# A decoder block on eight cores: the input tiles move from SyncE's DMA queue to ScalarE's

## The chip, the cores and the metric

One Trainium2 chip; the kernel runs on 8 of its cores at once, each with its own 64 of the 512 tokens. The metric is the device time in microseconds (us) of the slowest core. Engines: PE is TensorE (matmuls), DVE is VectorE, ACT is ScalarE, POOL is GpSimd, SP is SyncE, which here only issues DMAs. A name with a q (SPq, ACTq) is that engine's sequencer, where DMAs are issued. A DMA's bytes travel in packets over 16 DMA engines that all queues share; the profile calls SP's queue q1, ACT's q10 and POOL's q0.

## The reference

All in float32, one layer, sequence 512, model width 2048. Cut to what matters:

```python
h = rms_norm(x, norm_mix_pre)
z = h @ w_in                      # q | k | v | u | gate_attn | gate_ssm
o_attn = sliding_window_gqa_sinks(rope(q), rope(k), v, sinks)      # window 128
o_ssm = s5_mixer(u, lam_re, lam_im, log_dt, b, c, d_skip, w_glu)   # complex scan over all tokens
mixed = (sigmoid(gate_attn) * (o_attn @ w_branch[:1024])
         + sigmoid(gate_ssm) * (o_ssm @ w_branch[1024:])) @ w_out
x = x + rms_norm(mixed, norm_mix_post)
h2 = rms_norm(x, norm_mlp_pre)
x = x + rms_norm(relu(h2 @ w_up) ** 2 @ w_down, norm_mlp_post)
```

The scan needs u of every earlier token, so each core computes u for its whole window of 512 tokens, and the rest only for its own 64.

## The kernel before

**Weights.** All weight matrices stand in DRAM as one stream of 218 units of 1 MB (`wstream`, 128 rows of 8 KB each), in the order in which PE uses them. SP issues them one after the other into a ring in SBUF (`RAW`): 12 slots at first, 4 more once the space of h is free. `unit(n)` (L355) waits on `sub_done` until PE has finished the unit that held the slot, so units 0 to 11 wait for nothing, and unit 12 waits for unit 0, 13 for 1, 14 for 2. Unit 0 goes as two halves of 512 KB. PE takes the units strictly in order (loop at L1190), and between them, at fixed unit numbers, does the small matmuls of the other stages.

**Input.** x, transposed, is 16 tiles of 128 rows by 512 tokens (256 KB each). The first two tiles go alone and the other 14 in pairs, 7 DMAs of 512 KB made of 2 KB rows. In the kernel before SP issues them between the first weight units, on one queue, in the order of use (L365 to L379); x_landed[k] tells of pair k. ACT first issues `gain` and the state parameters on its own queue (L526, L527). Then per tile it squares x for the norm's statistics (L532, L542) and scales x by the gain in place (L534, L545), which makes h; the scale 1/rms is applied after the matmuls. POOL adds the squares pair by pair into `XSUM` (L410 to L421), and after the fourth pair issues the load of `BBAR`.

**First units.** Units 0 to 3 hold, for 4 tiles of h each, the weights of u (two blocks of 128 channels, all 512 tokens) and of k and v (`window_half`, L1001). It waits for each tile of h. After unit 2 PE waits until all eight pairs of squares are added and sums them over the rows by a matmul with ones (L1196 to L1198); only then comes unit 3. From unit 4 on come the blocks of q, the gates, and three more stretches of u.

**What follows.** When unit 3 is done, ACT copies u out and DVE scales it. SP, after unit 16 of the stream (which waits for PE's unit 4), stores it to DRAM (L385), waits, and loads it again in another layout (L392). After unit 9 PE multiplies it by the block weights (`block_inputs`, L1130, matmuls at L1125). POOL prepares those block weights (powers, L430; products with b, L464 to L469), which it starts only after its adding loop. Later stretches repeat this three more times; then come attention's output, the gated unit, w_out, w_up and w_down.

Of the kernel before, what the change touches and what calls it, by code (L numbers as in the profile page):

```python
# [36 lines left out]
KT = D // P  # L37
# [8 lines left out]
ONCE = ONCE_AT[-1]  # L46
# [140 lines left out]
def build(nc, wstream, xT, x_own, gains, params, b_rows, c_pad, consts, out):  # L187
# [4 lines left out]
    def at(name, shape, kib, dt=F32):  # L192

        return nc.alloc_sbuf_tensor_at(name, [P] + shape, dt, offset=base + int(kib * 1024))
# [4 lines left out]
    XT = at("x", [KT, T], 96)  # L199
# [50 lines left out]
    CONSTS = at("consts_in", [ONCE], 202)  # L250
# [14 lines left out]
    with ExitStack() as ctx:  # L265
# [3 lines left out]
        def sem(name):  # L269
            return ctx.enter_context(nc.semaphore(name))  # L270
# [6 lines left out]
        x_landed = [sem(f"x_landed{k}") for k in range(8)]  # L277
        x_first_landed, sq_first = sem("x_first_landed"), sem("sq_first")
        gain_landed, consts_landed, par_landed, b_landed = (
            sem("gain_landed"), sem("consts_landed"), sem("par_landed"), sem("b_landed"))  # L280
# [41 lines left out]
        def job_bank(j):  # L322
            return main[:, 2 + j % 2]
# [11 lines left out]
        def blk4(b):  # L335
            return slice(4 * b, 4 * b + 4)
# [16 lines left out]
        @block.sync  # L353
        def _(sp):
            def unit(n):  # L355
                if BEFORE[n] is not None:
                    sp.wait_ge(sub_done, 2 * BEFORE[n] + 2)
                if n < N_UNIT - 1:
                    sp.dma_start(RAW[:, SLOT[n]], wstream[n].rearrange("p (h m) -> p h m", h=2)).then_inc(raw_landed[SLOT[n]], 16)
                else:  # L360
                    for h in range(2):
                        sp.dma_start(RAW[:, SLOT[n], h], wstream[n, :, HALF * h:HALF * h + HALF]
                                     ).then_inc((first_half_landed, raw_landed[SLOT[n]])[h], 16)

            def window_tiles(k):  # L365

                sp.dma_start(XT[:, 2 * k:2 * k + 2], xT[2 * k:2 * k + 2].rearrange("k p t -> p k t")).then_inc(x_landed[k], 16)

            sp.dma_start(XT[:, 0], xT[0]).then_inc(x_first_landed, 16)
            sp.dma_start(RAW[:, 0, 0], wstream[0, :, 0:HALF]).then_inc(first_half_landed, 16)  # L370
            sp.dma_start(XT[:, 1], xT[1]).then_inc(x_landed[0], 16)
            window_tiles(1)
            sp.dma_start(RAW[:, 0, 1], wstream[0, :, HALF:]).then_inc(raw_landed[0], 16)
            for k in range(2, 8):
                window_tiles(k)
                if k % 2:
                    unit(k // 2)
                if k == 3:
                    sp.dma_start(CONSTS[:], consts[:, 0:ONCE]).then_inc(consts_landed, 16)  # L379
            for n in range(4, N_UNIT):  # L380
                unit(n)
                if n in STORE_AFTER:
                    p = STORE_AFTER.index(n)
                    sp.wait_ge(u_scaled, p + 1)
                    sp.dma_start(u_dram[2 * p:2 * p + 2].rearrange("a i c g k -> (c g) (a i) k"),  # L385
                                 UST[:].rearrange("p a (i k) -> p (a i) k", i=L)).then_inc(u_stored, 16)
                if n in LOAD_AFTER:
                    p = LOAD_AFTER.index(n)
                    sp.wait_ge(u_stored, 16 * (p + 1))
                    if p:  # L390
                        sp.wait_ge(v_done, p)
                    sp.dma_start(UG[:].rearrange("p (a g) k -> p a (g k)", a=2),  # L392
                                 u_dram[2 * p:2 * p + 2].rearrange("a i c g k -> (i c) a (g k)")).then_inc(ug_landed, 16)
            for i in range(4):
                sp.wait_ge(y_out_ready, i + 1)
                sp.dma_start(out[:, blk4(i)], ZG[:, blk4(i)]).then_inc(out_stored, 16)
            sp.wait_ge(out_stored, 64)
# [84 lines left out]
        def _(act):  # L482
# [36 lines left out]
            def evacuate(j):  # L519
# [3 lines left out]
                    act.wait_ge(merged, j - 2)  # L523
                copy(ZS[:, j % 2], job_bank(j)).then_inc(block_read, 1)

            act.dma_start(GAIN[:], gains.rearrange("p (a k) -> p a k", a=4)).then_inc(gain_landed, 16)  # L526
            act.dma_start(A3[:], params).then_inc(par_landed, 16)  # L527
            act.wait_ge(ones_set, 1)
            nc.scalar.activation(ZS[:, 0, 0:1], ONES[:, 0:1], ACT.Square)
            act.wait_ge(gain_landed, 16)  # L530
# [20 lines left out]
            def heads(j):  # L551

                kind, b, _, _ = JOBS[j]
                if kind == "glu" and b >= 2:
                    act.wait_ge(merged, j)
                    nc.scalar.activation(SG[:, blk4(b - 2)], job_side(j), ACT.Sigmoid).then_inc(turned_read[j % 2], 1)
# [29 lines left out]
            for n in range(2, N_UNIT):  # L586
# [18 lines left out]
                if n - 1 in V_AT:  # L605
                    p = V_AT.index(n - 1)
# [8 lines left out]
                if n - 1 in TI_AT:  # L615
                    p = TI_AT.index(n - 1)
# [15 lines left out]
                if n in C_AT:  # L632
                    p = C_AT.index(n)
# [34 lines left out]
                if n - 1 in Y_AT:  # L668
                    p = Y_AT.index(n - 1)
# [15 lines left out]
        def _(v):  # L685
# [82 lines left out]
            def first_work(j):  # L768

                kind, b, _, _ = JOBS[j]  # L770
                if kind == "glu" and b >= 2:
                    return
# [585 lines left out]
```

## Time and profile before

| | |
|---|---|
| time, median of 2 runs | 776.25 us (773.06 to 779.45) |
| the profiled execution, slowest core | 773.06 us |
| its span, first to last instruction (core 3) | 771.0 us (the eight cores: 760.5 to 771.0) |
| PE busy | 594.4 us, 77% of the span |
| DVE, ACT, POOL busy | 192.6, 100.9, 109.0 us |
| moved by DMA | 241.30 MB, a mean of 313 GB/s |
| SP's queue | 92.9% of 16 DMA engines' time |
| ACT's and POOL's queues | 1.0% and 0.4% |
| chain that ended last | DMA 61%, PE 34%, DVE 2%, ACT 1% |

How to read it: the kernel has two parts. In the first 356 us PE runs through the stages of the mixing layer and is busy nearly all the time; in the rest it waits for the weight stream. A busy PE is not always PE at its peak, since the ends of matmuls are modelled. Engines off the chain may idle at no cost.

### The profile page before, as it was taken

To read this page: it belongs to the slowest core of one execution; us is meant where nothing else is said; L and a number is where in the kernel's file an instruction comes from. 1 tells how busy PE (TensorE), PEld (TensorE's weight loads), DVE (VectorE), ACT (ScalarE), POOL (GpSimd) and SP (SyncE) were. 2 spreads that over 40 slices of the span, in tenths; PEclk is the share of its full clock that TensorE was granted. 3 is DMA by queue.
4 is the path that set the end of the run, shared out by engine and by line. 5 is a ranking of instruction groups with operands and counts; after the bars stand their busy time and mean duration, and the time that the engine had idled before them with its cause. 6 is when DMAs were issued, how large, how long until landed. Compare 5 with 4: busy or idle time off the path is not lost.

```text
span 771.0 us, 8567 instructions; the slowest of 8 cores (760.5 to 771.0 us)
## 1 busy us (share of the span) xinstructions
PE 594.4 (77%) x3542; PEld 244.3 (32%) x3542; DVE 192.6 (25%) x453; ACT 100.9 (13%) x195; POOL 109.0 (14%) x158
## 2 busy tenths in 40 slices
PE   8999799999999669997866666766665666666665
PEld 5554444444443334433322222222221111111112
DVE  5950089179285190103200000000000000000003
ACT  5510121320331122102100000000000000000002
POOL 3779433006004000000000000000000000000000
PEclk9999899999999878999999999999999999999998
DMA  8999799669989999999999999999999999999991
GB/s 240 329 337 312 224 286 303 227 213 299 325 309 314 318 339 337 343 331 337 344 335 340 343 337 343 345 332 339 340 341 338 328 338 342 343 338 329 340 316 45
DMA packets 47061, 241.30 MB, mean 313 GB/s; under 512 B 13616, under 2 KB 15152, under 8 KB 19376
## 3 DMA queue, kind: packets, MB, share of 16 engines
q1 hardware_dynamic: 43936, 237.80, 92.9%
q10 hardware_dynamic: 2800, 1.92, 1.0%
q0 software_dynamic: 288, 1.05, 0.4%
q8 instruction: 28, 0.46, 0.2%
q14 instruction: 9, 0.07, 0.0%
HBM read 237.86 MB, written 2.88 MB: 312 GB/s over the span
## 4 chain that ended last, share of the span: by engine, by line
DMA 61%; PE 34%; DVE 2%; ACT 1%; issue 1%; SPq 0%; ACTq 0%; DVEq 0%
DMA w_raw<-wstream 52%; PE main L1020 14%; PE main L1013 14%; DMA u_scratch<-u_stage 7%; PE side L1125 3%; DMA u_by_block<-u_scratch 2%; PE side L1027 1%; PE side L1153 0%; PE side L1150 0%; PE side L1115 0%; PE side L1163 0%; ACT L671 0%; DVE chain_tmp L910 0%; DVE chain_tmp L908 0%; PE side L1182 0%
## 5 line engine op out<-in xcount | busy, mean ns | idle before, releaser
L1020 PE MATMUL main<-w_raw,h_own 128*64 128x512 f32 x832 | 201.2, 608 | 64.8 <-DMA w_raw<-wstream 58.9
L1020 PE MATMUL main<-w_raw,relu_squared 128*64 128x512 f32 x512 | 124.0, 604 | 77.4 <-DMA w_raw<-wstream 77.4
L1013 PE MATMUL main<-h,w_raw 128*128 128x512 f32 (+1 forms) x320 | 127.0, 553 | 2.1 <-DMA w_raw<-wstream 1.9
L1020 PEld LDWEIGHTS main<-w_raw,h_own 128*64 128x64 f32 x832 | 57.4, 138 | 174.7 <-issue 151.3
L1020 PEld LDWEIGHTS main<-w_raw,relu_squared 128*64 128x64 f32 x512 | 32.7, 136 | 167.1 <-DMA w_raw<-wstream 96.2
L483 ACT ACTIVATE product_stage<-main 128x512 f32<-128x512 f32 x46 | 27.5, 597 | 444.1 <-PE main L1020 440.9
L1013 PEld LDWEIGHTS main<-h,w_raw 128*128 128x128 f32 x320 | 59.1, 193 | 70.4 <-issue 64.7
L852 DVE TENSOR_TENSOR out_by_gain<-side,gain 128x256 f32<-128x256 f32 x8 | 3.4, 420 | 221.3 <-ACT out_squares L571 221.3
L479 POOL TENSOR_TENSOR relu_squared<-relu 128x256 f32<-128x256 f32 x16 | 9.8, 612 | 311.9 <-DVE relu L798 311.9
L798 DVE SCALAR_TENSOR_TENSOR relu<-side,stats 128x256 f32<-128x256 f32 x16 | 6.8, 425 | 181.3 <-PE side L1027 181.3
L1027 PEld LDWEIGHTS side<-consts_in,product_stage 128*64 128x64 f32 x736 | 30.4, 140 | 27.5 <-issue 21.7
L1027 PE MATMUL side<-consts_in,product_stage 128*64 128x64 f32 x736 | 30.1, 224 | 2.8 <-ACT product_stage L483 2.8
L1020 PE MATMUL main<-w_raw,mixed 128*64 128x512 f32 x128 | 28.1, 594 | 0.8 <-ACT product_stage L483 0.7
L464 POOL TENSOR_TENSOR powers_by_b<-b_bar,powers 128x512 f32<-128x512 f32 x8 | 9.2, 1154 | 119.8 <-PE side L1115 119.7
L1125 PE MATMUL side<-u_by_block,block_weights 128*64 128x64 f32 x256 | 11.5, 269 | 9.7 <-DMA u_by_block<-u_scratch 9.7
L1020 PE MATMUL main<-w_raw,o_attn 128*64 128x512 f32 x64 | 18.0, 689 | 0.0
L881 DVE TENSOR_TENSOR chain_tmp<-block_states,powers 128x896 f32<-128x896 f32 x8 | 13.8, 1719 | 14.9 <-ACT own_block_states L483 14.8
L1020 PE MATMUL main<-w_raw,y_gelu 128*64 128x512 f32 x64 | 16.0, 639 | 0.5 <-issue 0.5
L910 DVE TENSOR_TENSOR chain_tmp<-chain_tmp,own_states 128x128 f32<-128x128 f32 x32 | 15.5, 483 | 1.1
L483 ACT ACTIVATE block_weights<-side 128x512 f32<-128x512 f32 x16 | 8.7, 593 | 51.8 <-PE side L1115 32.5
L954 DVE TENSOR_SCALAR c_padded<-c_padded 128x256 f32<-128x256 f32 x4 | 1.2, 291 | 56.8 <-DMA c_padded<-c_pad 56.8
L908 DVE TENSOR_TENSOR chain_tmp<-own_states,powers 128x128 f32<-128x128 f32 x28 | 14.7, 525 | 0.8
(189 smaller groups left out, 437.8 us busy)
## 6 DMA issues: line engine op xcount, KB each, us to landing
w_raw<-wstream SPq DMA_DIRECT2D x216, 1024.0 KB, 33.0
x<-x_t SPq DMA_DIRECT2D x7, 512.0 KB, 16.7
w_raw<-wstream SPq DMA_DIRECT2D x4, 512.0 KB, 19.4
u_scratch<-u_stage SPq DMA_DIRECT2D x4, 512.0 KB, 14.5
u_by_block<-u_scratch SPq DMA_DIRECT2D x4, 512.0 KB, 9.7
c_padded<-c_pad ACTq DMA_DIRECT2D x4, 256.0 KB, 12.4
x<-x_t SPq DMA_DIRECT2D x2, 256.0 KB, 5.2
b_bar<-b_rows POOLq DMA_DIRECT2D x1, 512.0 KB, 8.6
```

Source lines behind the costliest of these rows:

```text
L464: tt(AB[:, :, 0], xr, pr, ALU.mult)
L479: tt(AP[:, blk4(b)], T32[:, b % 2], T32[:, b % 2], ALU.mult).then_inc(ap_ready, 1)
L483: copy = lambda o, x, **kw: nc.scalar.activation(o, x, ACT.Copy, **kw)
L798: stt(out=T32[:, b % 2], in0=x, scalar=0.0, in1=across(STAT[:, 2], 4), op0=ALU.max, op1=ALU.mult).then_inc(read, 1)
L852: tt(ZG[:, blk4(i)], side[:, i, 0:4 * OWN].rearrange("p (m t) -> p m t", m=4), by_tile(GAIN[:, 1 + 2 * turn_no, blk4(i)]), ALU.mult).then_ ...
L881: link(tt(t, VP[:], powers(s, slice(9, 17), 2 * CHUNKS), ALU.mult))
L908: tt(t1, src, power(0, k, [PAIR_TILES, 2, n]), ALU.mult)
L910: link(tt(t1, t1, dst, ALU.add))
L1013: ins = mm(banks[m], w[:, c], H[:, k] if tokens is None else by_slot(H[:, k])[:, :, tokens], start=a and not (one_bank and m == 1), stop=z)
L1020: ins = mm(bank[OWN * i:OWN * i + OWN], x[:, k0 + i], w[:, BLK * i:BLK * i + BLK], start=first, stop=last)
L1027: ins = mm(to[f, m // 2], stage[:, 64 * m:64 * m + 64], TWICE[:], start=True, stop=True)
L1125: ins = mm(side[64 * g:64 * g + 64, 2 + c, (2 * q + r) * tokens:(2 * q + r + 1) * tokens], TT[0:rows, c, q, r, 64 * g:64 * g + 64], x[0:ro ...
```

## The change

SP no longer issues x. It issues weights from its first instruction: the two halves of unit 0, unit 1, the constants, units 2 and 3, and then the same loop as before. ACT issues all tiles of x on its queue, before its first computation: tile 0, `gain`, tile 1, the parameters, and the 7 pairs, 11 DMAs in a row. Waits, semaphores, sizes and all other instructions stay.

```diff
-            def window_tiles(k):
-
-                sp.dma_start(XT[:, 2 * k:2 * k + 2], xT[2 * k:2 * k + 2].rearrange("k p t -> p k t")).then_inc(x_landed[k], 16)
-
-            sp.dma_start(XT[:, 0], xT[0]).then_inc(x_first_landed, 16)
             sp.dma_start(RAW[:, 0, 0], wstream[0, :, 0:HALF]).then_inc(first_half_landed, 16)
-            sp.dma_start(XT[:, 1], xT[1]).then_inc(x_landed[0], 16)
-            window_tiles(1)
             sp.dma_start(RAW[:, 0, 1], wstream[0, :, HALF:]).then_inc(raw_landed[0], 16)
-            for k in range(2, 8):
-                window_tiles(k)
-                if k % 2:
-                    unit(k // 2)
-                if k == 3:
-                    sp.dma_start(CONSTS[:], consts[:, 0:ONCE]).then_inc(consts_landed, 16)
+            unit(1)
+            sp.dma_start(CONSTS[:], consts[:, 0:ONCE]).then_inc(consts_landed, 16)
+            unit(2)
+            unit(3)
             for n in range(4, N_UNIT):
                 unit(n)
...
+            act.dma_start(XT[:, 0], xT[0]).then_inc(x_first_landed, 16)
             act.dma_start(GAIN[:], gains.rearrange("p (a k) -> p a k", a=4)).then_inc(gain_landed, 16)
+            act.dma_start(XT[:, 1], xT[1]).then_inc(x_landed[0], 16)
             act.dma_start(A3[:], params).then_inc(par_landed, 16)
+            for k in range(1, KT // 2):
+                act.dma_start(XT[:, 2 * k:2 * k + 2], xT[2 * k:2 * k + 2].rearrange("k p t -> p k t")).then_inc(x_landed[k], 16)
             act.wait_ge(ones_set, 1)
```

## Rows read from the trace of the kernel before

**Rows 1.** The page, part 2: DMA engines' busy tenths, 40 slices of 19.3 us.
```profile
DMA  8999799669989999999999999999999999999991
```

**Rows 2.** Windows: us, then busy per engine (instructions), PEclk, DMA share, GB/s.
```profile
80.00:90.00 10.00, 5.95 (x86) 4.25 (x84) 0.00 (x0) 2.29 (x7) 5.90 (x6) 0.66 0.88 237
...
160.00:170.00 10.00, 10.00 (x52) 4.48 (x52) 9.52 (x25) 1.64 (x5) 0.00 (x0) 1.00 0.43 161
170.00:225.00 55.00, 52.71 (x374) 24.76 (x370) 38.15 (x93) 12.97 (x30) 13.84 (x12) 0.97 0.99 318
...
356.00:756.00 400.00, 257.16 (x1332) 82.75 (x1328) 17.37 (x37) 15.76 (x28) 9.79 (x16) 0.99 0.99 335
```

**Rows 3.** Waits, of PE in 85 to 140 us and of SP: total, times, longest.
```profile
PE side L1125 <- DMA u_by_block<-u_scratch: 3.0, 1, 3.0
...
SPq L359 <- PE main L1020: 422.5, 160, 12.0
```

**Rows 4.** Timeline of PE: start, duration, what, count [idle before, releaser].
```profile
7.49 30.61 PE L1013 MATMUL main<-h,w_raw 128*128 128x512 f32 x96 [1.90 <-DMA w_raw<-wstream]
38.08 1.10 PE L1198 MATMUL side<-square_sum,ones 128*128 128x512 f32 x2
39.02 9.63 PE L1013 MATMUL main<-h,w_raw 128*128 128x512 f32 x32
...
84.88 3.68 PE L1125 MATMUL side<-u_by_block,block_weights 128*64 128x64 f32 x64 [3.05 <-DMA u_by_block<-u_scratch]
...
150.24 2.08 PE L1125 MATMUL side<-u_by_block,block_weights 128*64 128x64 f32 x64
```

**Rows 5.** The view of line L367, the seven pairs of x: issues, landing.
```profile
L367 SPq DMA_DIRECT2D x<-x_t x7: 432/888/5037, 2.1 to 10.3; - x7
...
DMA to landing us min/median/max: 7.4/16.7/22.7
```

**Rows 6.** Timeline of ACT: first square, and square of a later pair.
```profile
4.59 0.63 ACT L532 ACTIVATE x_squares<-x 128x512 f32<-128x512 f32 x1 [1.40 <-DMA gain<-gains]
...
33.09 1.04 ACT L542 ACTIVATE x_squares<-x 128x1024 f32<-128x1024 f32 x1
```

**Rows 7.** Timeline of POOL: the last two additions of squares.
```profile
34.66 1.60 POOL L416 TENSOR_TENSOR x_squares<-x_squares 128x512 f32<-128x512 f32 x1
36.34 1.60 POOL L417 TENSOR_TENSOR square_sum<-square_sum,x_squares 128x512 f32<-128x512 f32 x1
```

**Rows 8.** Queues in 85 to 88 us: packets, MB, share of 16 engines.
```profile
q1 hardware_dynamic: 82, 0.63, 70.5%
q10 hardware_dynamic: 82, 0.15, 20.6%
```

**Rows 9.** Queues in 275 to 280 us.
```profile
q1 hardware_dynamic: 200, 1.45, 82.6%
q10 hardware_dynamic: 202, 0.21, 13.2%
```

**Rows 10.** Queues in 26 to 28 us.
```profile
q0 software_dynamic: 99, 0.39, 61.9%
q1 hardware_dynamic: 116, 0.23, 38.0%
```

**Rows 11.** Queues in 12 to 14 us.
```profile
q1 hardware_dynamic: 330, 0.66, 105.1%
```

**Rows 12.** Queues in 143 to 144 us.
```profile
q1 hardware_dynamic: 27, 0.18, 56.2%
q10 hardware_dynamic: 168, 0.16, 53.6%
```

**Rows 13.** Timeline of SP: its first issue and its fourteenth.
```profile
0.75 0.38 SPq L369 DMA_DIRECT2D x<-x_t  x1
...
10.26 5.04 SPq L367 DMA_DIRECT2D x<-x_t  x1
```

**Rows 14.** DMA issues in 3.08 to 3.12 us: KB each, us to landing.
```profile
x<-x_t SPq DMA_DIRECT2D x1, 512.0 KB, 11.5
```

## The prediction

> **What bounds the kernel now.** I read the page's slices and a table of windows first, then the waits, then the timelines of the first 90 us. DMA is busy nine tenths or more almost everywhere, but not in slices 5, 8 and 9 [rows 1]. The windows say why: in 160 to 170 us PE is busy all the time and DMA at 0.43, so the weight ring is full there and SP can only issue when PE frees a slot; SP's waits on PE are 422.5 us [rows 2, 3]. From 170 us on DMA is at 0.99 up to 756 us, at 318 to 335 GB/s [rows 2]. So the end is set thus: while the ring is full, PE's place in the stream sets how far the weights can have come, and what is left then takes its bandwidth time. A delay of PE up to about 165 us is therefore a delay of the end, unless PE idles there and can catch up. It hardly does: between 48.6 us, where unit 3 ends, and 225 us its one long wait is 3.05 us for u_by_block [rows 3, 4].
>
> What sets PE's place early is x. Unit 3 starts after the statistics matmul (38.08 us, 1.10), which needs the squares of all tiles [rows 4]. The last pair of x is issued at 10.3 us and lands 22.7 us later, at 33.0 [rows 5]; ACT squares it (1.04) and POOL adds it in two operations, to 37.94 us [rows 6, 7]. PE comes to that matmul at 38.08, so x is as late as it may be already. Unit 3 then takes 9.63 us, to 48.6 [rows 4].
>
> **What the change does, part by part.**
>
> *SP loses nine issues of x.* The first weight half can be issued at 0.75 us, and up to unit 11 nothing holds it back but the queue's depth. PE waited 1.90 us for that half [rows 4]; with h late (below) the gain is nothing. All weights arrive earlier, up to the full ring. I cost this at nothing: the ring is full again before PE needs more, and then the stream stands where PE lets it.
>
> *x goes to another queue.* The DMA engines now have two queues with work from the first microsecond. How do they share? In 85 to 88 us SP's queue carried 8 KB weight rows and ACT's 2 KB rows: 82 packets of each [rows 8]. In 275 to 280 us, 8 KB beside 1 KB: 200 and 202 [rows 9]. In 26 to 28 us, POOL's 4 KB rows beside x's 2 KB rows on SP's queue: 99 and 116 [rows 10]. So the queues alternate packet by packet, whatever a packet's size. A pair of x is 256 packets of 2 KB (330 packets were 0.66 MB) [rows 11], a weight unit 128 of 8 KB. Beside weights, x gets one fifth of the bytes.
>
> The rate of such turns: 82 in 3 us is 27 per us at 265 GB/s [rows 8], and 335 GB/s [rows 2] over 10.2 KB is 33. I take 33, since a long stretch with both queues full is nearer to the tail than to three microseconds just after a pause; a pair then takes 256/33 = 7.8 us. When x was alone, a pair took 256 packets at 165 per us, 1.6 us [rows 11].
>
> *When x lands.* Packets start at about 2 us. Tile 0 beside half a unit of 4 KB rows, `gain` beside the other half, tile 1 beside unit 1, the parameters beside the constants: 128 turns each, of 6, 4.4, 10.2 and 2.5 KB, or 3 MB; at the 240 GB/s of the page's first slice that is about 12 us, so the first pair begins at 13 to 14 us. Five pairs, 3 to 11, go beside units 2 to 11, which have just as many packets: 39 us, to 52. POOL's `BBAR` (0.52 MB at 330 GB/s) adds 1.6: 54. Units 12 and 13 have been freed by units 0 and 1 by then, so the sixth pair takes 7.8, to 61. Unit 14 waits for the end of unit 2, which falls at about the same time, so the last pair lies between 1.6 and 7.8; with 4.5 it lands at 66 us. Bounds: 60 us (turns at 36 per us, the last pair alone) to 76 us (27 turns per us). Before it was 33.0.
>
> *From there to unit 3.* ACT 1.04, POOL two additions with no backlog (1.3 each as in the middle of the loop, 1.6 in the rows [rows 7]), 3.8 in all with their handovers; the statistics matmul 1.1; unit 3 9.6. PE has idled for several microseconds before it, after which it is slow: the 64 matmuls after the 3.05 us wait took 3.68 us where the same 64 took 2.08 later, and that window's granted clock is 0.66, a mixture of 1.2 and 2.4 GHz [rows 2, 4]. I add 2.3. Unit 3 ends at 66 + 3.8 + 1.1 + 9.6 + 2.3 = 82.8 instead of 48.6: 34.2 late.
>
> *ACT issues eleven DMAs before it computes.* An issue takes 0.38 us, but the fourteenth on SP took 5.04 [rows 13]: 2,688 packets had been issued with it, and when it ended at 15.3 the pair issued at 3.1 had just landed (11.5 us) [rows 14], so some 1,600 were outstanding. ACT's queue gets 2,304, so ACT is held until about 700 have landed, that is until the first pair, near 22 us. Only then comes the first square, which before came at 4.59 [rows 6]; PE starts near 24 us instead of 7.49. This costs nothing on top, since the last pair at 66 us comes later anyway: after 24, PE does unit 0 in some 10 us and then waits tile by tile. If x came fast, it would count (rivals). The parameters land some 5 us later; DVE's chain on them has until POOL ends its loop.
>
> *What is given back.* Between unit 3 and the block matmuls PE has some 33 us of work, so it comes there at 116. The store of u is issued when unit 4 is done (near 92), finds a nearly empty queue, and the reload is there by about 106. So the wait of 3.05 us and the slow restart (3.68 - 2.08 = 1.6) go: 4.7 back. POOL's products with b follow its loop by the same 16 us as before and still come before PE.
>
> **Sum**: 34.2 - 4.7 = +29.5 us. From 116 us on PE is as busy as it was, the ring is full, and the rest follows unchanged. On the profiled execution's 773.06 (span 771.0 and 2.1 around it) that is 802.6; on the median of the runs, 776.25, it is 805.8. I say 804. With the bounds of x, +23 to +40, its own range is 796 to 815.
>
> **Rivals.**
>
> *Sharing by bursts.* If an engine took all that one DMA gave it before it turned to the other queue, 16 packets of a pair would go against 8 of a unit. A pair would take 1.6 + 3.1 (1 MB at 335 GB/s) = 4.7 us, x would land at 13.5 + 7 x 4.7 + 1.6 = 48, unit 3 end at 65: +16 - 5 = +11, about 786. Against it: in 275 to 280 us the 1 KB packets were 256 to a DMA, 16 per engine, and still went one to one [rows 9]. The Trainium skill, DMA: Bandwidth & Descriptors, section Queues, rings and completion order, has the engine drain a whole packet, typically 9 to 17 descriptors, from one ring before it switches; by that rule the time is this rival's, by the rows it is my sum's. Chance 0.06.
>
> *Sharing by bytes.* x at half of 330 GB/s: 3.2 us a pair, landed by 37. Then ACT's hold counts: the first pair at 17, h at 19, three units to 50, unit 3 to 60.5: +12 - 5 = +7, about 781. Against it all of [rows 8 to 10]. Chance 0.05.
>
> *Not slower: ACT's packets go first.* In 143 to 144 us ACT's queue moved 168 packets beside 27 of SP's [rows 12]; if this held at the start, x would land by 20 us, ACT would hardly be held, and PE would run from 7 us as before: about 772. It decides from a pair in under 3.4 us, which keeps x at 37 and unit 3 where it was; under 5.6 us a pair, the loss stays below 2%. Against it: DMA was far from full in those microseconds of a full ring (161 GB/s a little later [rows 2]), so SP's queue was running dry. Chance 0.05.
>
> *Worse.* If the depth that held SP is shared by both queues, ACT's issues crawl, and x lands after 76 us: above 815. ACT's short issues beside a deep weight queue speak against it. Chance 0.04.
>
> **How the numbers follow.** My sum: 0.80. The range 784 to 815 takes in the bursts and leaves out 0.05 + 0.05 + 0.04 and a little of the first. A change of 2%, 15.5 us, is about what a measurement of this kernel can tell from none. Of my own case nearly all lies above 791.8, with the worse one 0.83; bursts, bytes and some of the low bound give 0.15 within 2%; faster by more than 2% would need 15 us that x's path doesn't hold: 0.02.
>
> **What would show it.** Right: in the first 50 us equal packet counts on q1 and q10; pairs of x landing some 7 to 9 us apart, the last near 66; ACT's first square near 22 us; the statistics matmul near 71 and the block matmuls near 116 without a wait; a gap of DMA from about 70 us until PE catches up; from 170 us on the same picture, 30 us later. Wrong: pairs 3 to 5 us apart (bursts or bytes), or a PE that is late at unit 3 and yet at the same place by 165 us, which would mean that my reading of the full ring is wrong.

## The result, and the profile after

The changed kernel takes 1.0402 times the time of the kernel before, 95% interval 1.0348 to 1.0457: slower, as forecast (804 us; 803.97 and 805.83 in the runs compared, beside a mean of 773.8 before). In most runs of this kernel and of the experiments one or more pairs of cores were granted a lower mean clock than the rest (mostly 0.91 to 0.94) and took some 22 us longer (hence a plain median of 826.63 us over 13 runs here, and 1.0702 for the whole runs without ACT's hold), so spans of cores below are medians over the other cores, beside those of before on the same chip, profiles are read on one of these cores, and ratios of whole runs stand only where runs without such pairs exist.

The profile of after is read on core 5. The first fence is the view of cores of before, the second that of after; both end after the span of core 5 and its clock.

```profile
core 5: 769.8 us, clock 0.962
```

```profile
core 5: 799.4 us, clock 0.954
```

That is 29.6 us more (cores 4, 6 and 7 have 27.6, 31.2 and 38.4 more in the same two views, and the runs compared 31.1). Where do they come from? First the queues of the changed kernel in 15 to 45 us (packets, MB, share of the engines), to be set beside [rows 8].

```profile
q1 hardware_dynamic: 1090, 7.96, 74.8%
q10 hardware_dynamic: 1089, 2.07, 25.0%
```

One packet of weights for one packet of x, 36 of each per microsecond, and x moves 2.07 MB in 30 us, 69 GB/s. In the kernel before it moved at 330 GB/s in its turns [rows 11]. ACT's timeline (start, duration, what, and in brackets the idle time before and what ended it) shows what becomes of it; the rows of before are [rows 6].

```profile
3.27 26.07 ACTq L522 DMA_DIRECT2D x<-x_t  x7
...
30.78 0.61 ACT L527 ACTIVATE x_squares<-x 128x512 f32<-128x512 f32 x1
...
48.31 1.06 ACT L537 ACTIVATE x_squares<-x 128x1024 f32<-128x1024 f32 x1 [5.85 <-DMA x<-x_t]
...
57.54 1.06 ACT L537 ACTIVATE x_squares<-x 128x1024 f32<-128x1024 f32 x1 [6.81 <-DMA x<-x_t]
...
64.76 1.06 ACT L537 ACTIVATE x_squares<-x 128x1024 f32<-128x1024 f32 x1 [3.13 <-DMA x<-x_t]
...
67.09 1.04 ACT L537 ACTIVATE x_squares<-x 128x1024 f32<-128x1024 f32 x1
```

ACT is held in its DMA issues until 29.4 us, squares the first tile at 30.8 instead of 4.6, and waits for x again from the third pair on. The seven pairs are one line of the view (durations in ns, then first and last start), and the last one's row gives the time from its issue to its landing:

```profile
L522 ACTq DMA_DIRECT2D x<-x_t x7: 532/991/14459, 3.3 to 22.2; - x7
```

```profile
x<-x_t ACTq DMA_DIRECT2D x1, 512.0 KB, 44.4
```

So the last pair lands at 66.6 us, before at 33.0 [rows 5], and ACT, still busy with the pair ahead of it, squares it at 67.1. POOL's last additions and PE's timeline follow; those of before are [rows 7] and [rows 4].

```profile
65.95 1.65 POOL L407 TENSOR_TENSOR x_squares<-x_squares 128x512 f32<-128x512 f32 x1 [4.60 <-ACT x_squares L537]
...
71.03 1.59 POOL L408 TENSOR_TENSOR square_sum<-square_sum,x_squares 128x512 f32<-128x512 f32 x1
```

```profile
32.29 24.38 PE L1008 MATMUL main<-h,w_raw 128*128 128x512 f32 x72 [26.38 <-ACT h L474]
59.40 8.00 PE L1008 MATMUL main<-h,w_raw 128*128 128x512 f32 x24 [2.74 <-ACT h L474]
72.76 2.05 PE L1193 MATMUL side<-square_sum,ones 128*128 128x512 f32 x2 [5.36 <-POOL square_sum L408]
74.60 10.74 PE L1008 MATMUL main<-h,w_raw 128*128 128x512 f32 x32
...
117.14 2.04 PE L1120 MATMUL side<-u_by_block,block_weights 128*64 128x64 f32 x64
119.00 1.03 PE L1015 MATMUL main<-w_raw,h_own 128*64 128x512 f32 x4
119.97 7.13 PE L1008 MATMUL main<-h,w_raw 128*128 128x512 f32 x16
```

PE idles 26.4 us before its first unit and 5.4 before the statistics matmul, which starts at 72.8 instead of 38.1. Unit 3 ends at 85.3 instead of 48.6. The block matmuls wait for nothing and take 2.04 us at full clock instead of 3.68; the stretch after them starts at 119.97, before at 90.04: 29.9 late. The windows (as in [rows 2]) show that about this delay stays to the end:

```profile
70.00:80.00 10.00, 7.24 (x12) 3.18 (x13) 6.22 (x3) 1.97 (x2) 9.31 (x27) 0.66 0.17 73
...
190.00:200.00 10.00, 10.00 (x54) 4.51 (x54) 9.52 (x25) 1.57 (x5) 0.00 (x0) 1.00 0.43 156
200.00:255.00 55.00, 51.54 (x372) 24.51 (x369) 38.51 (x95) 12.96 (x30) 13.85 (x12) 0.97 0.98 319
...
386.00:786.00 400.00, 261.49 (x1357) 84.63 (x1359) 17.38 (x37) 16.29 (x29) 9.78 (x16) 0.99 0.99 337
```

In 70 to 80 us DMA is busy at 0.17: once the slot of unit 2 is filled again, all slots are full and PE frees none until unit 3 ends. Each later window shown answers to the one 30 us earlier in the kernel before [rows 2]: 0.43 at 156 GB/s beside 0.43 at 161, then 0.98 at 319 beside 0.99 at 318, and the tail at 337 beside 335. The weights that came early bought nothing.

### The profile page after: what moved, and what is told of

It is laid out like the page before. It is cut to its first block, busy times and chain, and to the rows that moved or that the text cites. A ratio compares the mean times of both kernels' runs of the same rounds, so it can differ in the third digit from the quotient of the medians.

```text
span 823.1 us, 8567 instructions; the slowest of 8 cores (790.7 to 823.1 us)
## 1 busy us (share of the span) xinstructions
PE 619.5 (75%) x3542; PEld 252.3 (31%) x3542; DVE 172.4 (21%) x453; ACT 101.1 (12%) x195; POOL 106.1 (13%) x158
## 4 chain that ended last, share of the span: by engine, by line
DMA 57%; PE 35%; DVE 3%; ACTq 2%; issue 1%; ACT 1%; POOL 0%; SPq 0%; DVEq 0%; POOLq 0%
DMA w_raw<-wstream 48%; PE main L1015 16%; PE main L1008 13%; DMA x<-x_t 6%; ACTq L522 2%; PE side L1120 2%; DMA u_scratch<-u_stage 2%; DMA u_by_block<-u_scratch 2%; PE side L1022 1%; PE side L1110 1%; DVE chain_tmp L876 0%; PE side L1158 0%; DVE chain_tmp L905 0%; DVE chain_tmp L903 0%; PE side L1148 0%
## 5 line engine op out<-in xcount | busy, mean ns | idle before, releaser
L1015 PE MATMUL main<-w_raw,h_own 128*64 128x512 f32 x832 | 211.0, 634 | 65.0 <-DMA w_raw<-wstream 59.0
L1008 PE MATMUL main<-h,w_raw 128*128 128x512 f32 (+1 forms) x320 | 141.6, 603 | 28.1 <-ACT h L474 27.9
L1015 PEld LDWEIGHTS main<-w_raw,h_own 128*64 128x64 f32 x832 | 59.1, 142 | 180.8 <-issue 152.8
L1008 PEld LDWEIGHTS main<-h,w_raw 128*128 128x128 f32 x320 | 64.1, 209 | 105.8 <-issue 99.8
L474 ACT ACTIVATE product_stage<-main 128x512 f32<-128x512 f32 x46 | 27.5, 597 | 446.0 <-PE main L1015 446.0
L876 DVE TENSOR_TENSOR chain_tmp<-block_states,powers 128x896 f32<-128x896 f32 x8 | 13.7, 1717 | 13.4 <-ACT own_block_states L474 13.3
L1015 PE MATMUL main<-w_raw,o_attn 128*64 128x512 f32 x64 | 15.5, 603 | 0.0
L1015 PE MATMUL main<-w_raw,o_ssm 128*64 128x512 f32 x64 | 14.6, 592 | 0.0
L1015 PEld LDWEIGHTS main<-w_raw,mixed 128*64 128x64 f32 x128 | 9.0, 137 | 18.1 <-issue 16.5
L1120 PE MATMUL side<-u_by_block,block_weights 128*64 128x64 f32 x256 | 10.4, 255 | 5.4 <-DMA u_by_block<-u_scratch 5.4
L905 DVE TENSOR_TENSOR chain_tmp<-chain_tmp,own_states 128x128 f32<-128x128 f32 x32 | 13.7, 427 | 1.1
## 6 DMA issues: line engine op xcount, KB each, us to landing
w_raw<-wstream SPq DMA_DIRECT2D x216, 1024.0 KB, 32.9
```

Source lines behind the costliest of these rows:

```text
L474: copy = lambda o, x, **kw: nc.scalar.activation(o, x, ACT.Copy, **kw)
L876: link(tt(t, VP[:], powers(s, slice(9, 17), 2 * CHUNKS), ALU.mult))
L905: link(tt(t1, t1, dst, ALU.add))
L1008: ins = mm(banks[m], w[:, c], H[:, k] if tokens is None else by_slot(H[:, k])[:, :, tokens], start=a and not (one_bank and m == 1), stop=z)
L1015: ins = mm(bank[OWN * i:OWN * i + OWN], x[:, k0 + i], w[:, BLK * i:BLK * i + BLK], start=first, stop=last)
L1120: ins = mm(side[64 * g:64 * g + 64, 2 + c, (2 * q + r) * tokens:(2 * q + r + 1) * tokens], TT[0:rows, c, q, r, 64 * g:64 * g + 64], x[0:ro ...
```

## The experiments

The landing of x, the end of unit 3, and how much later than before the stretch behind the block matmuls starts (before at 90.04), are read from one core, all in us. Spans are medians of cores, beside those of before on the same chip, and the last number is their ratio.

| kernel | last x landed | unit 3 ends | stretch behind, later by | span of a core | beside before |
|---|---|---|---|---|---|
| before (core 3) | 33.0 | 48.6 | | | |
| changed (core 5) | 66.6 | 85.3 | 29.9 | | ratio of runs 1.0402 |
| no hold of ACT | 64.4 | 83.0 | 27.6 | 793.7 | 761.4: +32.3, 1.042 |
| weights wait for x | 31.7 | 55.0 | -0.4 | 764.8 | 761.4: +3.4, 1.004 |
| x in 4 KB rows | 51.8 | 69.0 | 13.5 | 776.7 | 761.4: +15.3, 1.020 |
| hold of ACT alone | 29.8 | 71.9 | 16.5 | 781.0 | 761.4: +19.6, 1.026 |
| PE delayed | 30.8 | 82.9 | 27.5 | 790.4 | 762.3: +28.0, 1.037 |
| x in 8 KB rows | 42.3 | 63.5 | 8.1 | 771.6 | 762.3: +9.3, 1.012 |
| 8 KB rows, weights wait | 28.5 | 57.4 | 2.0 | 765.5 | 762.3: +3.1, 1.004 |

**Is it ACT's hold, or the sharing?** One run takes the hold away and leaves the queues:

```diff
-            for k in range(1, KT // 2):
+            def window_tiles(k):
                 act.dma_start(XT[:, 2 * k:2 * k + 2], ...)      # pair k
+
+            for k in range(1, 4):
+                window_tiles(k)
...
                     copy(H[:, m], XT[:, m], scale=GAIN[:, 0, m:m + 1]).then_inc(h_ready, 1)
+                if k + 4 < KT // 2:
+                    window_tiles(k + 4)
```

> The changed kernel, but ACT issues only three pairs of x before it computes and each further pair inside its loop, four ahead. ACT is no longer held for 25 us; x still shares the engines with the weights. Theory (x is late because the two queues alternate packet by packet): ACT's first square comes near 8 us, the last pair of x still lands between 65 and 71 us, and the time stays that of the changed kernel, 1.03 to 1.05 of before. Rival (ACT's held sequencer is the cause): the time falls to within 1% of before.

ACT's first square and the square of its last pair, then PE's unit 3 (core 2):

```profile
9.78 0.63 ACT L530 ACTIVATE x_squares<-x 128x512 f32<-128x512 f32 x1 [3.42 <-DMA gain<-gains]
...
64.52 1.04 ACT L540 ACTIVATE x_squares<-x 128x1024 f32<-128x1024 f32 x1
...
72.05 10.95 PE L1013 MATMUL main<-h,w_raw 128*128 128x512 f32 x32
```

ACT computes 21 us earlier, x comes only some 2 us earlier (64.4), and a core takes 1.042 times before, no less than with the hold. So the hold costs nothing measurable beside the sharing. The other way round, the kernel before with the hold alone:

```diff
+            act.wait_ge(x_landed[6], 16)
             act.wait_ge(ones_set, 1)
             nc.scalar.activation(ZS[:, 0, 0:1], ONES[:, 0:1], ACT.Square)
```

> The kernel before with one wait more: ACT does nothing until pair 6 of x has landed, near 31 us, which is about as long as the changed kernel holds ACT. x lands as before, by 33 us. Theory: PE starts near 32 us instead of 7.5, unit 3 ends near 72 instead of 48.6, of the 24 us some 5 are given back at u_by_block, so 1.02 to 1.03 of before: the hold alone would be more than half of the loss, though without it (e1) the loss stays. Rival (only the last tile of x counts): within 0.7% of before.

ACT's release and PE's unit 3 (core 7):

```profile
28.45 0.20 ACT L530 ACTIVATE product_stage<-ones 128x1 f32<-128x1 f32 x1 [25.43 <-DMA x<-x_t]
...
62.30 9.63 PE L1014 MATMUL main<-h,w_raw 128*128 128x512 f32 x32
```

With x all there by about 30 us, the hold costs 19.6 us per core. So each of the two is enough for a loss, they overlap, and the later one, x, sets it.

**Is it the weights that x shares with?** SP is made to wait for x:

```diff
+            sp.wait_ge(x_landed[1], 16)
             unit(1)
             sp.dma_start(CONSTS[:], consts[:, 0:ONCE]).then_inc(consts_landed, 16)
+            sp.wait_ge(x_landed[4], 16)
             unit(2)
+            sp.wait_ge(x_landed[6], 16)
             unit(3)
```

> The changed kernel, but SP waits for pair 1 of x before unit 1, for pair 4 before unit 2 and for pair 6 before unit 3, so x has the DMA engines nearly to itself. Theory (sharing with the weights makes x late): x has landed by 28 to 34 us, as before the change; what is left of ACT's hold, to some 14 us, costs a little, and the time is 1.00 to 1.012 of before. Rival (a cause that is not the weights, as the depth of ACT's queue or its issue): 1.03 or more.

PE's statistics matmul and unit 3 (core 5):

```profile
44.52 1.02 PE L1196 MATMUL side<-square_sum,ones 128*128 128x512 f32 x2
45.38 9.63 PE L1011 MATMUL main<-h,w_raw 128*128 128x512 f32 x32
```

The loss falls from 31 to 3.4 us with x still on ACT's queue, so nearly all of it comes from the weights beside x. Unit 3 still ends 6.4 us late, as ACT is held in its issues until 10.4 us and PE starts at 13.3; but behind the block matmuls PE is back at its old place (89.6 beside 90.0). Where the 3.4 us arise then, these runs do not show.

**By packets, bytes or bursts?** The same bytes in fewer, longer rows, by another layout in DRAM:

```diff
-... xT[2 * k:2 * k + 2].rearrange("k p t -> p k t") ...         # 256 rows of 2 KB a pair
+... xT[k] ...                                                   # 128 rows of 4 KB
-"x_t": window.reshape(KT, P, T)
+"x_t": np.ascontiguousarray(window.reshape(KT // 2, 2, P, T).transpose(0, 2, 1, 3))
```

> The changed kernel with x laid out in DRAM so that a pair of tiles is 128 rows of 4 KB, not 256 of 2 KB; the same bytes in half the packets. Theory (one packet of each queue in turn, whatever its size): a pair takes about 4.7 us instead of 8, the last lands near 47 us, and the time is 1.008 to 1.02 of before. Rival (queues share by bytes, or by whole DMAs): landing and time stay those of the changed kernel, 1.04.

> The changed kernel with tiles 4 to 15 of x laid out as three DMAs of 128 rows of 8 KB, tiles 2 and 3 as one of 128 rows of 4 KB: the same queues and bytes, 896 packets where there were 2,048. Theory (packet by packet): x gets half of the bytes, the last tiles land near 39 us, ACT is hardly held, and the cores take 1.00 to 1.012 of before. Rival: x as late as in the changed kernel, near 67 us, 1.04.

The queues with 4 KB rows in 20 to 35 us (core 3):

```profile
q1 hardware_dynamic: 451, 3.30, 66.7%
q10 hardware_dynamic: 452, 1.65, 33.9%
```

and with 8 KB rows in 15 to 30 us (core 5):

```profile
q1 hardware_dynamic: 350, 2.61, 55.7%
q10 hardware_dynamic: 351, 2.05, 41.4%
```

Still one to one, and x's bytes beside the weights' go from one in five to one in three to nearly one in two. The last tile lands at 66.6, 51.8 and 42.3 us, the loss is 31, 15.3 and 9.3 us (runs with 8 KB rows: 1.0101, interval 1.0063 to 1.0140). I had expected 47 and 39 us. Both land later: the first pair comes only at 20.9 and 23.7 us, late as in the changed kernel (below), and with 4 KB rows the pairs then come 4.8 to 5.8 us apart where I had put 4.7. Sharing by bytes would have changed nothing here. Sharing by what one DMA hands to an engine is excluded by the changed kernel itself: each pair of x gave an engine 16 packets and each unit 8, and the counts were still equal.

**Is a late PE a late end?** The kernel before with 150 idle matmuls after the statistics:

```diff
+DELAY = 150
...
                     mm(side[:, 3], ONES[:], XSUM[:], start=True, stop=True).then_inc(stat_done, 1)
+                    for _ in range(DELAY):
+                        mm(side[:, 0, 0:P], ONES[:], ONES[:], start=True, stop=True)
```

> The kernel before with 150 more matmuls of ones by ones between the statistics matmul and unit 3, into a bank that nobody reads; x, weights and queues as before. At 0.24 us each PE is 36 us late at unit 3, as in the changed kernel, but for no other reason. Theory (a late PE early on is a late end, since the weight ring is full until 170 us): some 5 us are given back at u_by_block and the time is 1.037 to 1.045 of before. Rival (the weight stream bounds the kernel and hides an early delay): below 1.02.

The inserted matmuls, of which the profile counts each as two, and the block matmuls (core 7):

```profile
39.77 33.66 PE L1201 MATMUL side<-ones 128*128 128x128 f32 x300
...
114.69 2.04 PE L1126 MATMUL side<-u_by_block,block_weights 128*64 128x64 f32 x64
```

They took 33.7 us, not 36; 28.0 come out at the end, 5.7 are given back. PE is 27.5 us late behind the block matmuls, so what is given back is given back up to there, and the stream of weights hides nothing of the rest, whatever its cause.

**Can the new queue win anything?** 8 KB rows and weights that wait:

```diff
+            sp.wait_ge(x_landed[2], 16)
             unit(2)
+            sp.wait_ge(x_landed[4], 16)
             unit(3)
+            sp.wait_ge(x_landed[6], 16)
             for n in range(4, N_UNIT):
```

> As the one with 8 KB rows, and SP also waits for tiles 4 to 7 of x before unit 2, for 8 to 11 before unit 3 and for 12 to 15 before unit 4. Theory: x has landed by 30 to 32 us, PE starts near 9 us and is held once more by units 1 and 2, unit 3 ends within 3 us of before (48.6), and the wait at u_by_block takes up the rest: 0.995 to 1.005 of before. So the move to the other queue gains nothing even when x is not late. Rival (two queues start the kernel faster): below 0.994.

PE's unit 3 (core 5):

```profile
47.76 9.63 PE L1013 MATMUL main<-h,w_raw 128*128 128x512 f32 x32
```

x is there by 28.5 us, earlier than before, and still unit 3 ends 9 us later, because tiles 2 and 3 land only at 18.2 us, after tile 1 and the parameters beside unit 1 and the constants, and PE, which had started 4 us late, at 11.5, stands until 20.1. Within 3 us of 48.6 was wrong; the time, 1.004, was not, since the wait at u_by_block took up most of it.

**The wait at u_by_block.** The give-back rests on it. Two runs of the kernel before move SP's store of u, and in the second also the reload, from unit 16 of the stream to unit 14:

```diff
-STORE_OFF = [1, 1, 5, 3]
-LOAD_OFF = [1, 8, 6, 6]
+STORE_OFF = [-1, 1, 5, 3]
+LOAD_OFF = [1, 8, 6, 6]          # second run: [-1, 8, 6, 6]
```

> The kernel before with one number changed: SP stores the first stretch of u after unit 14 of the stream instead of 16, so that two units fewer stand ahead of the store on its queue; the reload stays after unit 16. Theory (the wait of 3 us for u_by_block and the slow restart after it come from the queue ahead of the store): the reload is there before PE, and the time is 0.992 to 0.998 of before. Rival (the wait is hidden or replaced): 1.000.

> The kernel before with two numbers changed: SP stores the first stretch of u after unit 14 of the stream and loads it again right behind, so that neither stands behind units 15 and 16. Theory (what PE waits for at u_by_block is the queue ahead of the store and, in the run before this one, of the reload): the reload is there by 78 us, PE does not wait at 82, and the time is 0.993 to 0.998 of before. Rival (no net gain, since the stream stands still while SP waits for the store): 0.999 to 1.003.

SP's store, its reload and PE's block matmuls in the first (core 0):

```profile
53.37 0.38 SPq L385 DMA_DIRECT2D u_scratch<-u_stage  x1
...
71.42 0.38 SPq L392 DMA_DIRECT2D u_by_block<-u_scratch  x1
...
86.25 3.39 PE L1125 MATMUL side<-u_by_block,block_weights 128*64 128x64 f32 x64 [4.55 <-DMA u_by_block<-u_scratch]
```

and in the second (core 3):

```profile
70.82 0.38 SPq L392 DMA_DIRECT2D u_by_block<-u_scratch  x1
...
80.14 2.04 PE L1125 MATMUL side<-u_by_block,block_weights 128*64 128x64 f32 x64
```

In the first the store landed 7.7 us earlier, but units 15 and 16, issued behind it, now stood ahead of the reload: the wait moved and stayed (0.9999, interval 0.9975 to 1.0023), as its rival had it. In the second the wait is gone, and a core takes 758.6 us beside 761.3. That is the only version here clearly below the kernel before, by 0.35%, without an interval over whole runs; whether it holds is open. The stretch behind starts at 82.97 instead of 90.04, so only 2.7 of 7.1 us reach the end: a PE that is early here is not an end that is early by as much.

## Why the prediction was right, and where it was not

**What bounds the kernel**: held for delays, to within some 5 us. Where PE is 8 to 30 us late behind the block matmuls, the end is late by as much and up to 5 us more (the table; 33.7 us of matmuls gave 28.0). With weights that wait, 3 us are lost though PE is hardly late there, and an early PE gave less than its lead; neither was in my picture of the full ring.

**How the queues share**: held, one packet each, 1,090 to 1,089; how many go in one turn, equal counts do not show. The Trainium skill, DMA: Bandwidth & Descriptors, section Queues, rings and completion order, has a whole packet, typically of 9 to 17 descriptors, drained before the switch. If such a packet were all the rows that a DMA gives an engine, 16 for a pair and 8 for a unit, x would have moved two rows for one of weights, which the counts of this trace exclude. So the burst rival (786 us) falls, as do sharing by bytes and ACT's packets first: ACT's queue ran ahead only once the ring was full (134 packets beside 14 in 63 to 64 us).

**When x lands**: 66 foretold, 66.6 measured, but that this came out so close is luck, as two terms missed against each other. The first 3 MB had moved by 14.0 us, as foretold, yet the first pair landed at 24.6 us (issued at 3.3, on its way for 21.3) and not near 21; why is open. The turns were sized well: the next four pairs, `BBAR` among them, took 32.9 us where I had put 32.8. The last pair, with hardly any weights left beside it, came 1.9 us after the one before it, where I had put 4.5.

**From there to unit 3**: 16.8 us foretold, 18.7 measured (66.6 to 85.3). The missed term is ACT and POOL's 3.8: it was 6.1 (to 72.76), since the last two pairs came so close that POOL had four additions of 1.6 us in a row (65.95 to 72.62). The slow clock was sized well: statistics and unit 3 took 12.6 us, foretold 13.0.

**ACT's hold**: foretold until 22 us, measured 29.4, PE's start 32.3 and not 24. The step that failed is the depth of 1,600 packets: when ACT was let go, 1,377 packets of its queue had still to move (counted from 29.34 us on, with the 16 short packets that each DMA has beside its rows). For SP's fourteenth issue the same count gives some 1,490 and not 1,600 (1,425 of 2,912 had moved by 15.3 us). That the hold would cost nothing on top held; taking it away did not lower the loss.

**What is given back**: 4.7 us foretold. Unit 3 was 36.7 us late, the stretch after the block matmuls 29.9, so 6.8 came back: also a wait of 1.0 us for ACT just before the block matmuls, and the four slow matmuls behind them (1.76 us, now 1.03), neither of which I had counted. So a delay 2.5 us larger than foretold and 2.1 us more given back made nearly the same sum, which is luck again: +29.5 foretold, +29.6 on core 5, +31.1 in the runs compared.

## What to carry to other kernels

In these runs two DMA queues with work shared by packets, so a stream of short rows beside one of long rows got the short share: count packets, not bytes, before a transfer that is waited for is moved to a queue of its own. Where the other stream is only prefetch, let it wait for the urgent one (here 1.004 instead of 1.040), or give the urgent one rows as long (1.010); here neither beat the single queue. And DMAs issued by an engine that also computes held it once the queue was deep: issue them a few ahead, inside the loop that uses them.

## What the runs showed of the hardware

ACT's seventh pair was let into its queue only when 1,377 packets were left to move there, the seventh's own among them, and ACT could run nothing in the 26 us that the seven issues took. Two queues of unlike rows lost no bandwidth: 334 GB/s in 15 to 45 us beside 335 in the tail. And the first 15 us were slow in both kernels: in 2 to 15 us 261 GB/s on core 3 before the change and 252 on core 5 after it.
